# Expert blocks of 104 places instead of 128, with another order of work at the first expert

### Which function is being tuned?

```python
def _moe(h, router_w, router_b, w_gate_up, w_down):
    t = h.reshape(B * S, D)                                   # D = 1024
    scores = jax.nn.sigmoid(t @ router_w)
    sel = scores + router_b
    grp_score = lax.top_k(sel.reshape(-1, 4, 4), 2)[0].sum(-1)
    best_grp = jnp.argmax(grp_score, axis=-1)
    in_grp = jnp.repeat(best_grp[:, None] == jnp.arange(4)[None, :], 4, axis=-1)
    _, e_idx = lax.top_k(jnp.where(in_grp, sel, -jnp.inf), 2)
    w_sel = jnp.take_along_axis(scores, e_idx, axis=-1)
    w_sel = w_sel / jnp.sum(w_sel, axis=-1, keepdims=True)
    gates = jnp.sum(jax.nn.one_hot(e_idx, 16) * w_sel[..., None], axis=1)
    gu = jnp.einsum('td,edf->tef', t, w_gate_up)              # 1024 x 1024 for each expert
    g_, u_ = jnp.split(gu, 2, axis=-1)
    act = jax.nn.silu(g_) * u_ * gates[..., None]
    return jnp.einsum('tef,efd->td', act, w_down)             # 512 x 1024 for each expert
```

### What was edited?

A block has 104 places in place of 128, and MORE, worked out from it, goes from 5 to 7. Tiles by place hold 104 partitions or 104 columns for each of their groups; the table of numbers 0 to 127 stays full, and its first 104 serve as place numbers. The number of thresholds in the ranking rises from one to two, since 384 is no multiple of 104. At the first expert ScalarE rounds the third weight piece ahead of the rows' high part; VectorE makes the second weight piece's low part ahead of the copies of the sorted token numbers, and then the rows' low part; the sort of the gates by slot moves on TensorE behind the first expert's gate and up products (and behind the turning of two modulation parts in layer 0), its copy on VectorE behind the first expert's SwiGLU.

```diff
-CAP = 128
+CAP = 104
 MORE = (2 * T - 1) // CAP
@@ addresses
-        xgT = gaf[:, 0:1024].rearrange("p (k c) -> p k c", k=KT)
-        actT = gaf[:, 2048:2560].rearrange("p (k c) -> p k c", k=4)
+        xgT = gaf[:, 0:KT * CAP].rearrange("p (k c) -> p k c", k=KT)
+        actT = gaf[:, 2048:2048 + 4 * CAP].rearrange("p (k c) -> p k c", k=4)
-        xgT_high, xgT_low = (gaf_r[:, i * 1024:(i + 1) * 1024] for i in range(2))
-        actT_high, actT_low = (gaf_r[:, 2048 + i * 512:2560 + i * 512] for i in range(2))
+        xgT_high, xgT_low = (gaf_r[:, i * 1024:i * 1024 + 8 * CAP] for i in range(2))
+        actT_high, actT_low = (gaf_r[:, 2048 + i * 512:2048 + i * 512 + 4 * CAP] for i in range(2))
@@ TensorE
-                pe.wait_ge(S("gates_placed"), l + 1)
-                for i in range(6):
-                    mm = pe.matmul(OB[0:CAP, 0:EVEN], hot_f[:, i, :], gate_b[:, i, :], start=(i == 0), stop=(i == 5),
-                                   skip_group_check=True)
-                mm.then_inc(S("gates_turned"), 1)
@@ split_piece, and the same for the low rows
-                                pe.matmul(out[n], high[:, 2 * q + k, :], w[:, k, n * 512:(n + 1) * 512],
+                                pe.matmul(out[n][0:CAP, :], high[:, 2 * q + k, :], w[:, k, n * 512:(n + 1) * 512],
@@
+                def gates_by_slot():
+                    pe.wait_ge(S("gates_placed"), l + 1)
+                    for i in range(6):
+                        mm = pe.matmul(OB[0:CAP, 0:EVEN], hot_f[:, i, :], gate_b[:, i, :], start=(i == 0), stop=(i == 5),
+                                       skip_group_check=True)
+                    mm.then_inc(S("gates_turned"), 1)
+
                 for e in range(NE):
                     gu(e)
                     if e + 1 < NE:
                         xturn(e + 1)
                     if e == 0 and l + 1 < DEPTH:
                         late_mod_sum(l + 1, 2)
                         late_mod_sum(l + 1, 3)
+                    if e == 0:
+                        gates_by_slot()
+                        pe.wait_ge(S("slot_gates"), l + 1)
                     if e >= 1:
                         dn(e - 1)
                     aturn(e)
@@ ScalarE
-                    ac.activation(xgT_high.rearrange("p (i n) -> p i n", i=2), TB_pair, ACT.Copy).then_inc(S("xgT_high"), 1)
+                    ac.activation(xgT_high.rearrange("p (i n) -> p i n", i=2), TB_pair[:, :, 0:4 * CAP], ACT.Copy)\
+                        .then_inc(S("xgT_high"), 1)
@@
                 piece_high("gu0", 0)
                 piece_high("gu0", 1)
+                piece_high("gu0", 2)
                 copy_x(0)
-                piece_high("gu0", 2)
@@ VectorE, and once more for the rank of a row
-                for k in range(2, T // CAP):
+                for k in range(2, -(-T // CAP)):
                     link(ve.tensor_scalar(e_tmp, rows, float(CAP * k), None, ALU.is_gt))
                     link(ve.tensor_tensor(e_more, e_more, e_tmp, ALU.add))
@@
-                    ve.tensor_tensor(halves_of(xgT_low), TB_pair, halves_of(xgT_high).bitcast(F32), ALU.subtract)\
+                    ve.tensor_tensor(halves_of(xgT_low), TB_pair[:, :, 0:4 * CAP], halves_of(xgT_high).bitcast(F32), ALU.subtract)\
                         .then_inc(S("xgT_low"), 1)
@@
-                    ve.tensor_tensor(actT_low, OB[:, :], actT_high.bitcast(F32), ALU.subtract).then_inc(S("actT_low"), 1)
+                    ve.tensor_tensor(actT_low, OB[:, 0:4 * CAP], actT_high.bitcast(F32), ALU.subtract).then_inc(S("actT_low"), 1)
@@
                 piece_low("gu0", 0)
+                piece_low("gu0", 1)
                 ve.wait_ge(S("ids_turned"), l + 1)
                 ve.tensor_copy(ids[0:CAP, :], SB[0][0:CAP, 0:BLOCKS]).then_inc(S("ids_known"), 1)
                 ve.tensor_copy(ids_f[0:CAP, :], SB[0][0:CAP, 0:BLOCKS])
-                ve.wait_ge(S("gates_turned"), l + 1)
-                ve.tensor_copy(slot_gate[:, :], OB[:, 0:EVEN]).then_inc(S("slot_gates"), 1)
-                piece_low("gu0", 1)
                 x_low(0)
@@
                     silu(e)
+                    if e == 0:
+                        ve.wait_ge(S("gates_turned"), l + 1)
+                        ve.tensor_copy(slot_gate[0:CAP, :], OB[0:CAP, 0:EVEN]).then_inc(S("slot_gates"), 1)
                     if e == 0 and l + 1 < DEPTH:
                         late_mod_add(l + 1, 2)
                         late_mod_add(l + 1, 3)
```

More of the change, by code:

```diff
@@ L276, in build @@
         num_b = con[:, 1193:1193 + BLOCKS]
-        num_c = con[:, 1193 + BLOCKS:1193 + BLOCKS + CAP]
-        sel_e = con[:, 1193 + BLOCKS + CAP:1193 + BLOCKS + CAP + NE]
+        num_p = con[:, 1193 + BLOCKS:1193 + BLOCKS + P]
+        num_c = num_p[:, 0:CAP]
+        sel_e = con[:, 1193 + BLOCKS + P:1193 + BLOCKS + P + NE]
         ones = sb("ones", [P, P])
@@ L1041, in split_piece @@
                         for k in range(2):
-                            mm = pe.matmul(out[n], low[:, 2 * q + k, :], w_high[:, k, n * 512:(n + 1) * 512],
+                            mm = pe.matmul(out[n][0:CAP, :], low[:, 2 * q + k, :], w_high[:, k, n * 512:(n + 1) * 512],
                                            start=False, stop=(q == pieces - 1 and k == 1))
@@ L1116, in one_more @@
                             for part in (more_high, more_low):
-                                mm = pe.matmul(sum_banks[g][:, 0:T], part[:, g * P:(g + 1) * P], more_select,
+                                mm = pe.matmul(sum_banks[g][:, 0:T], part[0:CAP, g * P:(g + 1) * P], more_select[0:CAP, :],
                                                start=(part is more_high), stop=(part is more_low))
@@ L1143, in spread @@
                     for part in (held_high[i], held_low[i]):
-                        mm = pe.matmul(sum_banks[g][:, 0:T], part[:, g * P:(g + 1) * P], select[i],
+                        mm = pe.matmul(sum_banks[g][:, 0:T], part[0:CAP, g * P:(g + 1) * P], select[i][0:CAP, :],
                                        start=False, stop=(last and part is held_low[i]), skip_group_check=True)
@@ L1468, in copy_act @@
                     ac.wait_ge(S("act_turned"), n + 1)
-                    ac.activation(actT_high, OB[:, :], ACT.Copy).then_inc(S("actT_high"), 1)
+                    ac.activation(actT_high, OB[:, 0:4 * CAP], ACT.Copy).then_inc(S("actT_high"), 1)
                 def copy_y(e):
@@ L1475, in copy_y @@
                         ac.wait_ge(S(f"y_stored{e % 2}"), 16 * (l * SENT // 2 + e // 2))
-                    ac.activation(yo[e % 2].rearrange("p (i n) -> p i n", i=2), SB_pair, ACT.Copy).then_inc(S("y_copied"), 1)
+                    ac.activation(yo[e % 2][0:CAP, :].rearrange("p (i n) -> p i n", i=2), SB_pair[0:CAP], ACT.Copy)\
+                        .then_inc(S("y_copied"), 1)
                 def store_y(e):
@@ L1486, in hold_y @@
                     ac.wait_ge(S(f"y_stored{e % 2}"), 16 * (l + 1) * SENT // 2)
-                    ac.activation(held_high[i].rearrange("p (i n) -> p i n", i=2), (SB_pair, G_pair)[i], ACT.Copy,
-                                  scale=slot_gate[:, e:e + 1]).then_inc(S("y_copied"), 1)
+                    ac.activation(held_high[i][0:CAP, :].rearrange("p (i n) -> p i n", i=2), (SB_pair, G_pair)[i][0:CAP],
+                                  ACT.Copy, scale=slot_gate[0:CAP, e:e + 1]).then_inc(S("y_copied"), 1)
                 def scale_rows(t):
@@ L1543, in one_more @@
                         ac.wait_ge(S(f"x_pe{l}"), b * 5 + 4)
-                        ac.activation(more_high.rearrange("p (i n) -> p i n", i=2), SB_pair, ACT.Copy,
-                                      scale=slot_gate[:, NE + b:NE + b + 1]).then_inc(S(f"x_act{l}"), 1)
+                        ac.activation(more_high[0:CAP, :].rearrange("p (i n) -> p i n", i=2), SB_pair[0:CAP], ACT.Copy,
+                                      scale=slot_gate[0:CAP, NE + b:NE + b + 1]).then_inc(S(f"x_act{l}"), 1)
                         ac.wait_ge(S(f"x_added{l}"), b + 1)
@@ L2092, in tokens_of @@
                     for t in range(TT):
-                        ins = ve.tensor_scalar(id_of[:, t, i:i + 1], ids_f[:, block:block + 1], float(-t * P), None, ALU.add)
+                        ins = ve.tensor_scalar(id_of[0:CAP, t, i:i + 1], ids_f[0:CAP, block:block + 1],
+                                               float(-t * P), None, ALU.add)
                     return ins
@@ L2098, in choose @@
                     for t in range(TT):
-                        ins = ve.tensor_scalar(dst[:, t * P:(t + 1) * P], num_c, id_of[:, t, i:i + 1], None, ALU.is_equal)
+                        ins = ve.tensor_scalar(dst[0:CAP, t * P:(t + 1) * P], num_p[0:CAP, :], id_of[0:CAP, t, i:i + 1],
+                                               None, ALU.is_equal)
                     return ins
@@ L2177, in low_of @@
                 def low_of(high, low, pair, gate):
-                    high = high.rearrange("p (i n) -> p i n", i=2)
```

(5 more changed lines are left out.)

### What does the profiler show before the change?

The page is one execution under the profiler, slowest core; times in us unless marked ns, Lnnn a source line. Parts: engine busy times, 40 slices in busy tenths (PEclk is TensorE's granted clock), DMA queues, the critical chain, the costliest instruction groups (busy, mean ns, idle before and its releaser), DMA issues.

```text
span 1462.8 us, 19999 instructions
## 1 busy us (share of the span) xinstructions
PE 1425.7 (97%) x7623; PEld 1214.2 (83%) x7623; DVE 1157.5 (79%) x1773; ACT 872.2 (60%) x1123; POOL 217.3 (15%) x248
## 2 busy tenths in 40 slices
PE   7999999999999999999999999999999899999996
PEld 5799998898967888888779999998997688888885
DVE  4668679976558999999866766999664799999986
ACT  3334577832246777777643366877222577777774
POOL 0100134300411100000240003441022111000001
PEclk9999999999999999999999999999999999999999
DMA  9765532246478999999746553231433899999983
GB/s 350 253 213 207 180 109 69 88 151 230 172 277 316 404 410 407 407 406 397 280 175 238 209 195 121 83 109 62 173 116 142 331 382 415 412 408 409 408 326 131
DMA packets 132581, 371.98 MB, mean 254 GB/s; under 512 B 9216, under 2 KB 12800, under 8 KB 132480
## 3 DMA queue, kind: packets, MB, share of 16 engines
q1 hardware_dynamic: 116368, 327.34, 59.2%
q0 software_dynamic: 10144, 24.13, 4.6%
q10 hardware_dynamic: 5968, 19.16, 3.2%
HBM read 350.66 MB, written 19.94 MB: 253 GB/s over the span
## 4 chain that ended last, share of the span: by engine, by line
PE 75%; DVE 11%; ACT 5%; issue 4%; DMA 3%; POOL 2%; SPq 0%; POOLq 0%; DVEq 0%; ACTq 0%
PE bank L642 29%; PE bank L1036 20%; PE bank L1042 10%; PE bank L654 3%; PE bank L1008 2%; DVE ring_r L1727 2%; PE bank L747 1%; DMA expert_rows<-gb 1%; PE bank L677 1%; DMA tmp<-expert_rows,posu 1%; DMA ring<-in_w_ada 1%; PE bank L1079 1%; PE bank L1144 1%; PE bank L987 1%; PE bank L864 1%
## 5 line engine op out<-in xcount | busy, mean ns | idle before, releaser
L2120 DVE TENSOR_TENSOR spot_low<-spot,piece_high 128x2048 fp32r<-128x2048 f32 x192 | 433.7, 2287 | 33.1 <-ACT piece_high L1450 31.6
L1450 ACT ACTIVATE piece_high<-spot 128x2048 fp32r<-128x2048 f32 x192 | 366.7, 1917 | 45.2 <-PE bank L1042 42.8
L1036 PE MATMUL bank<-piece_high,ga_r 128*128 128x512 f32 x768 | 308.7, 402 | 2.9 <-DVE spot_low L2120 1.6
L1036 PE MATMUL bank<-spot_low,ga_r 128*128 128x512 f32 x768 | 301.7, 393 | 0.0
L1042 PE MATMUL bank<-piece_high,ga_r 128*128 128x512 f32 x768 | 211.0, 396 | 3.7 <-DVE ga_r L2126 3.7
L642 PE MATMUL bank<-parts_r,gb_r 128*128 128x384 f32 x704 | 213.3, 340 | 0.0
L642 PE MATMUL bank<-parts_r,ga_r 128*128 128x384 f32 x768 | 200.3, 342 | 0.7 <-DVE gb_r L1727 0.7
L1042 PEld LDWEIGHTS bank<-piece_high,ga_r 128*128 128x128 f32 x768 | 144.0, 188 | 39.2 <-DVE ga_r L2126 5.0
L1036 PEld LDWEIGHTS bank<-piece_high,ga_r 128*128 128x128 f32 x768 | 144.3, 188 | 36.2 <-DVE spot_low L2120 2.4
L1036 PEld LDWEIGHTS bank<-spot_low,ga_r 128*128 128x128 f32 x768 | 144.6, 188 | 30.7
L642 PEld LDWEIGHTS bank<-parts_r,ga_r 128*128 128x128 f32 x768 | 137.6, 188 | 6.1 <-issue 5.0
(11 more groups left out here) (372 smaller groups left out, 2468.6 us busy)
## 6 DMA issues: line engine op xcount, KB each, us to landing
spot<-in_w_gate_up SPq DMA_DIRECT2D x128, 1024.0 KB, 7.9
spot<-in_w_down SPq DMA_DIRECT2D x64, 1024.0 KB, 8.0
ring<-in_w_ada SPq DMA_DIRECT2D x24, 2048.0 KB, 7.9
ring<-in_w_in SPq DMA_DIRECT2D x21, 2048.0 KB, 7.9
expert_rows<-gb ACTq DMA_DIRECT2D x28, 512.0 KB, 7.1
ring<-in_w_attn_proj SPq DMA_DIRECT2D x4, 2048.0 KB, 8.1
ring<-in_w_rnn_proj SPq DMA_DIRECT2D x4, 2048.0 KB, 12.7
ring<-in_w_out SPq DMA_DIRECT2D x4, 2048.0 KB, 7.7
```

The costliest lines, as they stand in the source:

```text
L1036: pe.matmul(out[n], high[:, 2 * q + k, :], w[:, k, n * 512:(n + 1) * 512], start=(q == 0 and k == 0 and i == 0), stop=False)
L1450: ac.activation(highs[p % HIGHS], spots[u], ACT.Copy).then_inc(S("piece_high"), 1)
L2120: ve.tensor_tensor(spots_low[u], spots[u], highs[p % HIGHS].bitcast(F32), ALU.subtract)\
```

### What were the times without the change?

| | before |
|---|---|
| median of 3 runs | 1465.15 us (1463.81 to 1469.19) |
| profiled execution | 1464.58 us, span 1462.8 us |
| TensorE products busy | 1425.7 us, 97% |
| TensorE weight loads busy | 1214.2 us, 83% |
| VectorE busy | 1157.5 us, 79% |
| ScalarE busy | 872.2 us, 60% |
| GpSimd busy | 217.3 us, 15% |
| share of the chain that ended last | TensorE 75%, VectorE 11%, ScalarE 5%, DMA 3% |

### Faster or slower?

Slower: a run takes 0.68% more time than it did.

The kernel after the change took 1475.8 us (1473.88 to 1476.61), that is 1.0068 of the time before (95% interval 1.0056 to 1.0079): about 10 us slower, where 4 us faster was forecast. Its profiled span is 1474.1 us.

The account below looks back on a forecast made before the run. The prediction took TensorE to bound the steady expert stage, with the gain at its head: 2 x 2.4 - 1 (sort) - 0.4 (ranking) + 1 (stores) = 4.4 us, giving 1460.7 us, range 1453 to 1467.

Parts of the forecast that it names:

- TensorE bounds the stage: Steady expert stage: TensorE's chain runs without a wait, eight products in 1.86 us and eight row transposes in 0.87 us.
- an expert with over 104 rows: Expert stage, strongest way to slower (slower 0.13): one further block costs some 40 us, to 1,505 us.
- The term of the transposes: Steady expert stage: row transposes keep 128 stationary columns and lose 24 moving ones; their pitch was expected to stay.
- a sort of 22 moving columns: Gate sort before the change: 0.11 us for each of 12 instructions, as much as a transpose of 128.
- The products with 512 moving columns: Steady expert stage: stationary side shrinks from 128 to 104 columns; pitch expected to stay, 0.23 us each.
- The head of the stage: Start of each layer's expert stage: earlier low parts and the moved gate sort save about 2.4 us a layer.
- the sort of the gates would give back 1 us in layer 0: Layer 0: the moved sort sits before modulation sums that VectorE waits to add, giving back about 1 us.
- The longer ranking: Ranking of tokens: longer, adding some 0.4 us in all, in steps like the 0.18 us copy.
- the 1 us forecast for them: Stores of an expert's results: smaller stores may save 1 us.

### Why was the prediction wrong?

**The main cause: a gather of 104 rows.** The kernel became slower because each expert's gather was narrowed from 128 to 104 rows. With the gather alone cut from 128 to 104 rows, the kernel before went from 1464.3 to 1481.2 us; with the gather alone put back to 128 rows, the kernel after went from 1475.8 to 1452.8 us. While such a gather runs, its own 4 KB packets take about 245 ns instead of 159 (medians), and the packets of the weight pieces that run beside it 238 ns instead of 160. Weight pieces are most of what DMA moves here: one expert needs 6 x 1.05 MB of them, and 0.43 MB each for the gather and the store. At the 407 GB/s of the kernel before, from 520 to 680 us, these 7.14 MB would take about 17.5 us, less than the 17.73 us that TensorE needs for an expert with narrow blocks. In the 4.8 us of one gather, packets of 238 ns in place of 160 cost DMA some 1.6 us, which makes about 19.1 us an expert by this estimate, more than TensorE needs. The gathers in the trace of the kernel after, issued from 572.90 to 668.85 us, stand 19.2 us apart on average, and the mean rate from 520 to 680 us is 372 GB/s. Eight buffers of pieces hide this for the first experts, and then ScalarE waits for pieces: 45 us in a stretch of 170 us where it had waited for no piece before.

**The step that failed: DMA was left out of the sum.** The forecast said that TensorE bounds the stage, had no term for the gather, which the change narrows too, and named as the strongest way to a slower kernel an expert with over 104 rows. No further block ran. That TensorE was the bound was true of the kernel before, but its trace had DMA busy at nine tenths or more from 480 to 680 us, and 407 GB/s from 520 to 680 us, where no slice went above 422: a loss of a tenth in the transfers (372 GB/s) was enough to pass the bound to DMA. A change to the shape of a transfer should have had a term with a sign to be found out.

**The term of the transposes was mis-sized.** The forecast held that a transpose keeps its pace since it still loads 128 stationary columns, arguing from a sort of 22 moving columns that took as long. It measured otherwise: the eight row transposes went from 0.87 to 0.71 us and the four of the activations from 0.44 to 0.36 us, about as 104 to 128 (0.81). Their rows and their moving columns both went from 128 to 104, so no run tells which of the two they follow. The products with 512 moving columns kept their pace nearly, as forecast (2.79 and 2.78 us for the twelve of a piece, on average). TensorE's period of an expert went from 18.06 to 17.73 us with full gathers; 0.24 us of this are the transposes, and the rest lies in the 72 products. Over 15 experts in two layers that is 9.9 us. The forecast had nothing of it.

**The head of the stage was right.** The forecast had 2.4 us a layer, of which the sort of the gates would give back 1 us in layer 0: 3.8 us. By the traces, from the end of the first expert's rows to the products with the low part, layer 1 took 5.54 us before (to 1148.66) and 3.04 us after (to 1152.34). The chains of waits, before and then after:

```profile
1137.50 5.62 PE bank L987 x48
...
1148.66 1.21 PE bank L1042 x4
```

```profile
1143.68 5.62 PE bank L988 x48
1149.32 0.87 ACT ga_r L1460
1150.23 2.10 PE bank L1031 x8
1152.34 0.92 PE bank L1037 x4
```

In layer 0 it was 5.52 us before and 3.12 us after, 2.4 us less as well. With the new order alone it was 3.29 us there, 2.2 us less, and at the second expert's first products 1.4 us of this were left: 0.8 us were given back, where 1 was forecast. The longer ranking cost 0.44 us in layer 1 where about 0.2 for each layer was forecast. With the stores alone cut to 104 rows the kernel took 1463.3 us against 1464.3, so that the 1 us forecast for them can't be told from none. With the new order alone, at 128 places, the kernel took 1461.4 us, 2.9 us less than before (1.5 to 4.4 by its interval).

**The sum, mended.** 2.9 us from the order and 9.9 us from TensorE's shorter period, less 0.4 us or more for the longer ranking, are about 12.4 us; with full gathers 11.5 us were measured, and 8.6 of them came when the blocks alone were narrowed in the kernel that had the new order. The narrow gather takes these 11.5 us and 11.5 us more. That the time still stayed within 1% of the old one is no merit of the forecast: a gain of 11.5 us, of which it had 4.4, made up for half of a loss of 23.0 us that it had left out.

**What stays open** is why, of the four sizes tried, only a gather of 128 rows runs at full pace. A row count that 16 engines can share evenly is not enough: with 112 rows, which could be 7 for each engine, the narrow blocks took 1469.7 us, and with 120 rows 1486.6 us, against 1452.8 us with 128. The Trainium skill's page DMA: Bandwidth & Descriptors says in its section on the descriptor swizzle that a 1 MiB transfer to 128 partitions is divided so that each DMA engine writes one port of SBUF. If a gather of fewer rows is divided in another way, engines may meet at a port; the slow packets on both queues would fit, but no run here shows which engine wrote which partition, so this is a guess. The same page, on back-pressure in remote DMA, has stalled writes of an engine stall its other queues too; here, in local transfers, the weight packets at 238 ns beside a gather of 104 rows and 160 ns otherwise look like that, but no run shows that they wait for the gather's writes.

### What carries over to other kernels?

When a change makes a transfer narrower, its time is an open question and not a saving: compute on 104 partitions if that helps, but let a gather that filled 128 fill them as before, and look at the rate of all queues while it runs. Where a profile shows DMA busy throughout a stage, price every touched transfer even if another engine sets the pace, for a loss of a tenth there can pass the bound on. And read a dip in GB/s at full DMA busy share as slow packets, not as a lack of requests.

### What did the runs show of the hardware that was not expected?

A gather of 104, 112 or 120 rows of 4 KB slowed most 4 KB packets of weights beside it, their median going from 160 to between 209 and 251 ns, while with one of 128 rows, with more bytes, it stayed at 159; a store of 104 rows did no harm (1463.3 against 1464.3 us). A float32 transpose went from 109 to 89 ns when its rows and moving columns went from 128 to 104 and its 128 stationary columns stayed. The narrow sort of the gates sped up with its stationary columns: 12 instructions took 1.36 us with 128 stationary and 22 moving columns, and 1.04 us with 104 and 24.
